# Hybrid decoder block on 8 cores: stores waited for at their readers, own tiles of a projection later in the order, first log decays on VectorE

**Profile.** The page is one execution under the profiler, slowest core; times in us unless marked ns, Lnnn a source line. Parts: engine busy times, 40 slices in busy tenths (PEclk is TensorE's granted clock), DMA queues, the critical chain, the costliest instruction groups (busy, mean ns, idle before and its releaser), DMA issues. The chain is left out here.

```text
span 916.5 us, 14224 instructions; the slowest of 8 cores (900.4 to 916.5 us)
## 1 busy us (share of the span) xinstructions
PE 787.3 (86%) x5534; PEld 700.0 (76%) x5546; DVE 514.1 (56%) x1063; ACT 353.7 (39%) x773; POOL 166.8 (18%) x167
## 2 busy tenths in 40 slices
PE   3899999999669999999999959658759858986598
PEld 2899988888458888888888849658659726775596
DVE  3554543334427766566545433996924648997681
ACT  3564532223124333333233126343233436763440
POOL 1000002722201101100000028201000113445320
PEclk9999999999879999999999979856957979999699
DMA  6544423333442553553553138001254659340361
GB/s 171 199 120 122 86 62 120 93 92 88 99 112 71 136 140 86 144 124 100 144 130 85 40 89 233 1 2 47 67 119 136 141 155 280 89 128 23 96 181 46
DMA packets 135027, 100.74 MB, mean 110 GB/s; under 512 B 14512, under 2 KB 123056, under 8 KB 134832
## 3 DMA queue, kind: packets, MB, share of 16 engines
q1 hardware_dynamic: 134960, 99.83, 41.4%
HBM read 72.03 MB, written 27.79 MB: 109 GB/s over the span
## 5 line engine op out<-in xcount | busy, mean ns | idle before, releaser
L58 PE MATMUL ap_ps<-ap_w_hi,h_hi 128*128 128x260 f32 (+1 forms) x400 | 133.9, 335 | 4.0 <-DVE ap_w_lo L406 2.5
L60 PE MATMUL ap_ps<-ap_w_hi,h_lo 128*128 128x260 f32 (+1 forms) x400 | 130.9, 327 | 0.0
L59 PE MATMUL ap_ps<-ap_w_lo,h_hi 128*128 128x260 f32 (+1 forms) x400 | 130.4, 326 | 0.0
L736 DVE SCALAR_TENSOR_TENSOR cp_acc<-cp_ps,taps,cp_acc 128x512 f32<-128x512 f32 (+2 forms) x96 | 72.0, 750 | 80.8 <-ACT cp_acc L675 78.6
L58 PE MATMUL cp_ps<-h_hi,cp_kv_hi 128*128 128x512 f32 x256 | 101.8, 398 | 10.8 <-DVE cp_kv_lo L725 10.8
L59 PE MATMUL cp_ps<-h_lo,cp_kv_hi 128*128 128x512 f32 x256 | 101.0, 394 | 0.0
L60 PE MATMUL cp_ps<-h_hi,cp_kv_lo 128*128 128x512 f32 x256 | 100.9, 394 | 0.0
L58 PEld LDWEIGHTS ap_ps<-ap_w_hi,h_hi 128*128 128x128 f32 x400 | 76.9, 192 | 10.7 <-DVE ap_w_lo L406 3.1
L60 PEld LDWEIGHTS ap_ps<-ap_w_hi,h_lo 128*128 128x128 f32 x400 | 76.7, 192 | 6.4
L59 PEld LDWEIGHTS ap_ps<-ap_w_lo,h_hi 128*128 128x128 f32 x400 | 76.9, 192 | 5.9
L58 PE MATMUL cp_ps_own<-h_hi,cp_own_hi 128*128 128x256 f32 (+1 forms) x224 | 65.6, 293 | 1.2 <-DVE cp_own_lo L725 1.2
(11 more groups left out here) (256 smaller groups left out, 1812.6 us busy)
## 6 DMA issues: line engine op xcount, KB each, us to landing
w_stage<-in_w_in SPq DMA_DIRECT2D x48, 512.0 KB, 6.0
ap_x_ring<-in_x SPq DMA_DIRECT2D x16, 512.0 KB, 5.1
k_s<-ap_x_ring SPq DMA_DIRECT2D x32, 256.0 KB, 2.8
a_s<-cp_out_t SPq DMA_DIRECT2D x32, 256.0 KB, 3.5
early_keys<-k_s SPq DMA_DIRECT2D x12, 512.0 KB, 12.9
v_s<-ap_v_out SPq DMA_DIRECT2D x16, 256.0 KB, 2.9
dl_K<-a_s SPq DMA_DIRECT2D x16, 256.0 KB, 6.1
dl_V<-a_s SPq DMA_DIRECT2D x16, 256.0 KB, 4.8
```

The source lines that it names most:

```text
L58: nc.tensor.matmul(out, w_hi, x_hi, start=first, stop=False)
L59: nc.tensor.matmul(out, w_hi, x_lo, start=False, stop=False)
L60: return nc.tensor.matmul(out, w_lo, x_hi, start=False, stop=last)
L736: nc.vector.scalar_tensor_tensor(part, bank(turn, back, start), taps[:, tap_tile(turn), TAPS - 1 - back:TAPS - back], part, ALU.mult, ALU. ...
```

**Old kernel.**

- time, median of 3 (range): 919.69 us (916.32 to 989.71)
- profiled execution, its own time: 918.25 us
- its span (slowest core; all cores 900.4 to 916.5): 916.5 us
- TensorE busy / VectorE / ScalarE / GpSimd: 86% / 56% / 39% / 18% of the span
- mean DMA rate: 110 GB/s
- granted TensorE clock, mean of the slowest core: 0.918 of full speed

**Task.**

```python
h = rms_norm(x, norm_w)
proj = h @ w_in
(qkv_a, z_a, a_in, b_in, q_b, k_b, v_b, z_b, gate_a, gate_b) = split(proj)
qkv_a = silu(causal_depthwise_conv(qkv_a, conv_w))      # 4 taps
q_a, k_a, v_a = split(qkv_a)
q_a, k_a = l2norm(heads(q_a)), l2norm(heads(k_a))
beta = sigmoid(b_in)
g = -exp(a_log) * softplus(a_in + dt_bias)              # log decays
o_a = chunk_gated_delta_rule(q_a, k_a, v_a, g, beta)    # branch A
y_a = (rms_norm(o_a, dn_norm_w) * silu(z_a)) @ w_out_a
o_b = diff_attention(rms_norm(q_b), rms_norm(k_b), v_b, lam)   # branch B
y_b = (rms_norm(o_b, da_norm_w) * (1 - LAMBDA_INIT) * silu(z_b)) @ w_out_b
y = sigmoid(gate_a) * y_a + sigmoid(gate_b) * y_b
return x + y @ w_out
```

**Modification.** Three things change. The semaphores of the stores of the two projections live in the kernel and not in a stage; the waits for them move from the ends of the two blocks to the engines of the next block that read or overwrite what was stored. The own turns begin eight kv turns later, so that the first eight turns are key turns alone and the last four are gate tiles alone; the two weight tiles loaded ahead are now the first two key tiles. VectorE makes the first pass's log decays, GpSimd the other three passes'.

```diff
-CHAN_FIRST = (WIDTH, 0)
+CHAN_FIRST = (WIDTH, WIDTH + P)
...
+class Stored:
+    def __init__(self, nc, ctx):
+        sem = lambda n: ctx.enter_context(nc.semaphore("stored_" + n))
+        self.norm, self.v, self.convs = ([sem(f"{n}{i}") for i in range(2)] for n in ("keys_queries", "values", "convs"))
+        self.rows = [sem(f"rows{i}") for i in range(4)]
+        self.norm_end, self.v_end = [(TT + OT) // 2 * 32] * 2, [TT // 2 * 16] * 2
+
+    def wait(self, sp, group, end):
+        for semaphore, count in zip(group, end):
+            sp.wait_ge(semaphore, count)
...
# attention projection, end of the sync program
-            for i in range(2):
-                sp.wait_ge(s_st[i], NORMED // 2 * 32)
-                sp.wait_ge(s_vst[i], TT // 2 * 16)
-            sp.wait_ge(s_taps, TAPS * 16)
...
# channel projection, order of the turns
+    OWN_LAST = 4
-    for j in range(KV * TG):
-        kv = Turn()
+    for j in range(KV * TG + OWN_LAST):
+        if j < KV * TG:
+            kv = Turn()
...
-        if j < OWN_TILES:
+        i = j - KV * TG - OWN_LAST + OWN_TILES
+        if i >= 0:
             own = Turn()
-            own.own, own.no, own.tile, own.group, own.width = True, j, j, None, OWN
+            own.own, own.no, own.tile, own.group, own.width = True, i, i, None, OWN
...
# channel projection, end of the sync program
-            for i in range(2):
-                sp.wait_ge(s_st[i], len(convs) // 2 * 16)
-            for i in range(ROWS):
-                sp.wait_ge(s_str[i], len(gate_rows) // ROWS * 16)
...
# channel projection, ScalarE, ahead of its turns
+            act.wait_ge(k.s_taps, TAPS * 16)
+            k.s_stored.wait(act, k.s_stored.norm, k.s_stored.norm_end)
+            k.s_stored.wait(act, k.s_stored.v, k.s_stored.v_end)
...
# delta stage, sync program
+            stored.wait(sp, stored.convs, stored.keys_end)
             load_k(0)
             load_k(1)
...
+            stored.wait(sp, stored.convs, stored.convs_end)
             load_v(0)
             load_v(1)
+            stored.wait(sp, stored.rows, stored.rows_end)
...
# delta stage, GpSimd
-            log_decay(0)
+            k.s_stored.wait(pool, k.s_stored.convs, k.s_stored.convs_end)
+            k.s_stored.wait(pool, k.s_stored.rows, k.s_stored.rows_end)
             nc.gpsimd.memset(Y[0][:, :, :], 0.0).then_inc(s_zero, 1)
+            log_decay(1)
             nc.gpsimd.memset(X[:, :, :], 0.0).then_inc(s_zero, 1)
-            log_decay(1)
...
# delta stage, VectorE, first
+            for i in STREAMS:
+                nc.vector.tensor_tensor(Lg[:, i], rows(gt[:, :]), cols(k.g[:, i, 0:Q]), ALU.mult).then_inc(s_lg0, 1)
...
# delta stage, TensorE
-                    pe.wait_ge(s_lg, upto(n, i))
+                    if n:
+                        pe.wait_ge(s_lg, upto(n - 1, i))
+                    else:
+                        pe.wait_ge(s_lg0, i + 1)
```

More of the change, by code:

```diff
@@ L242, in phase_attn_proj @@
         s_tr, s_hi, s_lo = sem("transposed"), sem("hi_ready"), sem("lo_ready")
-        s_st, s_vst = [sem("stored0"), sem("stored1")], [sem("v_stored0"), sem("v_stored1")]
-        s_x, s_taps = [sem(f"x{i}_loaded") for i in range(X_RING)], sem("taps_loaded")
+        s_st, s_vst, s_taps = k.s_stored.norm, k.s_stored.v, k.s_taps
+        s_x = [sem(f"x{i}_loaded") for i in range(X_RING)]
         s_xsq, s_xms, s_xrs, s_xn = sem("x_squared"), sem("x_mean_ready"), sem("x_rstd_ready"), sem("x_scaled")
@@ L555, in phase_chan_proj @@
     turns = []
-    for j in range(KV * TG):
-        kv = Turn()
-        kv.own, kv.no, kv.tile, kv.group, kv.width, kv.lead = False, j, j // TG, j % TG, NB, 0
-        kv.new_weights, kv.conv = kv.group == 0, True
-        turns.append(kv)
-        if j < OWN_TILES:
+    for j in range(KV * TG + OWN_LAST):
+        if j < KV * TG:
+            kv = Turn()
+            kv.own, kv.no, kv.tile, kv.group, kv.width, kv.lead = False, j, j // TG, j % TG, NB, 0
+            kv.new_weights, kv.conv = kv.group == 0, True
+            turns.append(kv)
+        i = j - KV * TG - OWN_LAST + OWN_TILES
+        if i >= 0:
             own = Turn()
-            own.own, own.no, own.tile, own.group, own.width = True, j, j, None, OWN
-            own.new_weights, own.conv = True, j < HEADS
+            own.own, own.no, own.tile, own.group, own.width = True, i, i, None, OWN
+            own.new_weights, own.conv = True, i < HEADS
             own.lead = LEAD if own.conv else 0
@@ L597, in phase_chan_proj @@
         s_krs, s_out = sem("key_factor"), sem("out_ready")
-        s_tanh, s_row, s_st, s_str = sem("tanh_ready"), sem("gate_ready"), [sem("stored0"), sem("stored1")], [sem(f"gate_stored{i}") for i in range(ROWS)]
+        s_tanh, s_row, s_st, s_str = sem("tanh_ready"), sem("gate_ready"), k.s_stored.convs, k.s_stored.rows
         block = ctx.enter_context(nc.Block())
@@ L643, in _ @@
                     sp.dma_start(z_s[r] if r < KV else g_s[r - KV], row[:, r % ROWS]).then_inc(s_str[r % ROWS], 16)
-            for i in range(2):
-                sp.wait_ge(s_st[i], len(convs) // 2 * 16)
-            for i in range(ROWS):
-                sp.wait_ge(s_str[i], len(gate_rows) // ROWS * 16)
+            k.s_stored.keys_end = [sum(v % 2 == i for v in range(number(convs, kv_units[HEADS * TG - 1]) + 1)) * 16 for i in range(2)]
+            k.s_stored.convs_end = [len(convs) // 2 * 16] * 2
+            k.s_stored.rows_end = [len(gate_rows) // ROWS * 16] * ROWS
         @block.gpsimd
@@ L906, in phase_delta @@
         s_zero, s_state, s_neg = sem("zeros_written"), sem("state_zeroed"), sem("neg_decay")
+        s_lg0 = sem("log_decay_first_pass")
         s_lg, s_dt, s_d = sem("log_decay"), sem("decay_summed"), sem("decay")
@@ L943, in load_v @@
                     sp.dma_start(V[:, n % PER, i], a_s[HEADS + i, n * NB:(n + 1) * NB, :].rearrange("(q p) d -> p q d", p=P)).then_inc(s_v[n], 16)
+            stored = k.s_stored
+            stored.wait(sp, stored.convs, stored.keys_end)
             load_k(0)
@@ L974, in log_decay @@
                 for i in STREAMS:
-                    if n:
-                        pool.wait_ge(s_dt, upto(n - 1, i))
+                    pool.wait_ge(s_dt, upto(n - 1, i))
                     nc.gpsimd.tensor_tensor(Lg[:, i], rows(gt[:, :]), cols(k.g[:, i, n * Q:(n + 1) * Q]), ALU.mult).then_inc(s_lg, 1)
@@ L1985, in build @@
         k.early_loads.semaphores(nc, ctx)
+        k.s_stored = Stored(nc, ctx)
+        k.s_taps = ctx.enter_context(nc.semaphore("taps_loaded"))
         k.s_chan = [ctx.enter_context(nc.semaphore(f"chan_w{i}_loaded")) for i in range(CHAN_RAW)]
```

**Outcome.** New time over old: 0.9935, so faster.

The change made the kernel faster by 0.65%: the ratio of the times is 0.9935, with a 95% interval of 0.9916 to 0.9954. The medians are 912.29 us, against 918.25 us before in the same comparison, so the gain is 6.0 us, 4.2 to 7.7 by the interval. Some executions of either kernel run 2 to 8% longer, with the cores of one die at a lower granted clock, and the ratios leave these out. A later comparison of the same two kernels, told among the experiments, gave 0.9908 (0.9878 to 0.9937), or 8.5 us.

What follows compares the result with a forecast made beforehand. Two ends of stages, where every engine stands until the last stores have landed, were taken to bound the kernel around the change. Sum: 919.7 - 4.5 (first end) - 8.2 (second end) + 1 (weight splits) = 908 us, range 902 to 915.

Steps and rivals of the forecast that it cites:

- The first end saves 4.5 us: Attention projection's end to channel projection's first weight split: without the wait for stores' landing, 6.9 us fall to about 2.4.
- The 6.9 us that the sum started from: First end before: from VectorE's last piece ending at 250.71 us to ScalarE's first weight split at 257.65.
- a term without a working: First end: about 2.4 us estimated to remain, for issuing the last stores and the engines' meeting.
- The higher clock that it thought possible: Behind the first end: TensorE starts sooner, its first turn perhaps at a higher clock, counted as nothing.
- The second end saves 8.2 us: Channel projection's end: a gate tile's short tail replaces the last convolution's chain, saving about 8.2 us.
- the 10.5 us that it started from: Second end before: from the last convolution's first tap at 533.38 us to the recurrence's stage at 543.87.
- the 2.3 us that were to remain: Second end: a gate's 0.36 us activation, a short VectorE step and a store's issue, about 2.3 us by estimate.
- The new order moves TensorE's work without adding to it: Channel projection: reordered turns move TensorE's work but don't shrink it; only 1 us is charged, for weight splits.
- 1 us for weight splits: Channel projection's four short turns at the end: splits of weights charged as 1 us lost.
- Log decays on VectorE bring almost nothing: Recurrence's stage start: TensorE's transposes wait for the keys' load, 8.5 us in, and that delay stays.
- Eight lone key turns: Channel projection: should just keep TensorE busy; if held by taps, norms and stores, lose 23 us, ending near 931.
- The later stages keep their lengths: Stages behind the channel projection: same lengths as before, only starting earlier.

**Why the prediction held, and which of its terms were off.**

The main cause of the gain: engines stop standing at two ends of stages. At the first, the end of the attention projection, 4.86 us shrink to 1.39 us, and at the second, the end of the channel projection, 9.77 us to 1.52 us, means of eight cores, 11.7 us together. About 4.1 us of that come back in the channel projection itself, where TensorE takes 277.4 us instead of 273.3 us. With the moved waits alone (stores waited for at their readers, all else as before) the kernel took 914.34 us for 919.45 us. With the new order of turns alone (a turn projects one tile, and the last turns are now gate tiles, with little work behind their matmuls) it took 915.97 us. That is 5.0 us and 2.0 us, together near the 6.0 and 8.5 us that the two comparisons of the full change gave. As means of all cores' spans, over the executions that the ratios count, the gains are 5.1, 1.9 and, in the later comparison of the full change, 7.6 us.

Point by point:

- *The first end saves 4.5 us, from the wait for the last stores' landing.* The mechanism is right: before, the channel projection began 0.56 us behind the last store's landing on every core, and after it begins 0.4 us behind the last store's issue, 2.4 to 3.8 us ahead of its landing. The size was off by 1.0 us. It measured 3.5 us. The 6.9 us that the sum started from were read on the slowest core, and there this wait was the longest of the eight: two cores had 6.9 and 6.5 us, the six others 3.9 to 4.7 us. What remains was over-estimated, at 2.4 us, a term without a working, for 1.4 us. The higher clock that it thought possible behind this end, and counted as nothing, did not come: TensorE begins at 0.50 of its clock before and after.
- *The second end saves 8.2 us, because only a gate's short tail follows the last projection.* It measured 8.2 us, by the two changes together. That the number is met is partly luck: the 10.5 us that it started from were again the slowest core's, for 9.8 us on the mean of the cores, and the 2.3 us that were to remain measured 1.5 us, and the two errors cancel. The moved waits alone took 1.9 us there and the order alone 6.8 us: most of this standstill was no landing of a last store, but the last convolution's own chain.
- *The new order moves TensorE's work without adding to it; 1 us for weight splits.* This is the term that was mis-sized: the projection grew by 4.1 us on the mean of the cores. About 1.5 us are the transposes of the last three convolution turns (12 of them, and the steps of transposes rose from 11.1 to 12.6 us). They were part of the tail that the second end's 8.2 us counted as saved, and they still have to be done, now before the last projection. Another 2.2 us are waits for the low part of the weights of own tiles (the query and gate tiles), from 1.2 to 3.4 us; VectorE makes this part when it splits a tile's weights. The 1 us had been charged for the four short turns at the end, and there it measured 1.0 us; the other waits came at the query tiles and right behind them, which the prediction didn't look at. With these weights split a turn earlier the waits moved to the transposes (2.2 us there) and the projection took 276.9 us: VectorE's program, with its waits for GpSimd, sets the pace in those turns, not the place of the split.
- *Log decays on VectorE bring almost nothing, since the keys' load ends later.* Right in the result, but the reason was read on the slowest core and held on three of the eight: there TensorE stood 0.3 to 1.1 us for the keys before, and on the five others it went from the sums of the decays to the keys without a wait. After, six cores waited for the keys, 0.2 to 3.0 us. With the decays back on GpSimd the way from the stage's start to the first transpose of keys was 7.54 us, against 7.26 and 7.83 us in the two profiles of the full change, means of the cores, and the transposes came behind the keys' load on all eight cores. The four decays themselves took 2.50 us on VectorE and 4.03 us on GpSimd. The Trainium skill, "GPSIMD Engine Reference", section "Engine selection", puts elementwise work with two inputs on VectorE, GpSimd being about twice as slow; here the ratio is 1.6, and with the keys' load behind it no gain shows.
- *Eight lone key turns (without an own tile beside them) keep TensorE busy; if their chain of taps and norms held them, they would cost 23 us.* They take 5.93 us each, with ScalarE waiting 2.21 us for TensorE, so this way to a slower kernel did not come about.
- *The later stages keep their lengths.* The attention stage took 118.8 and 119.8 us in two profiles after, 119.5 us before. The delta stage, which follows the channel projection, took 185.5 and 186.9 us behind its first transpose of keys, for 184.8 us, so 0.7 and 2.1 us of the gain went there; why is open.

The sum of forecast terms, 11.7 us, was thus 3 to 6 us too high, and most of it lies in the projection's growth and in the core that the first end was read from. What the waits cost at each end is a store's landing: with the order alone 2.2 us pass between the last gate's step and the next stage, where 0.8 us pass without the wait. At the first end the last store took 3.0 to 5.5 us from issue to landing, by core; at the second the last convolution's store of 256 KB took 2.3 us before, and the last gate's of 128 KB 1.7 us with the order alone. The Trainium skill, "DMA: Bandwidth & Descriptors", section "Anatomy of one DMA — SWDGE (gpsimd) path", gives a DMA a fixed cost of about 2.0 us, most of it in completion; the trace agrees in size at the second end, with these 2.3 and 1.7 us from issue to landing, and not at the first. The stores here are issued by the sync engine and not by GpSimd.

**What to carry to other kernels.**

A wait for stores belongs where the data is read or its buffer overwritten; at the end of a stage it costs every engine the landing, 1.4 to 3.5 us at the two ends here, means of the cores. More than that can hang on which work comes last: a turn with five steps on three engines behind its matmuls leaves 7 us of tail, a turn with an activation and one short step behind them 1.5 us. When a tail is counted as saved, take out of it what has to be done all the same, and read a wait on all cores before its length goes into a sum.

**What the runs showed of the hardware that was not expected.**

A standstill half as long did not spare TensorE the low clock at the projection's start. On the slowest core before it had stood 10.8 us and on the slowest after 5.3 us, and both begin at a granted clock of 0.50, the 1.2 GHz level, for over 4 us. At the start of the delta stage the shorter standstill did help, on every core. Before, TensorE came back from 6.2 to 7.6 us without a matmul, and all eight cores began at 0.50, for over 3 us. After, it came back from 2.3 to 2.5 us, and all eight began at 1.00, the 2.4 GHz level; five stayed there, and three fell to 0.50 after 1.0 to 1.5 us, for over 3 us. With the waits alone or the order alone, where TensorE had stood 4.1 to 5.2 us, all sixteen cores began at 0.50. The windows of the kernel before (stretch, its length, TensorE busy, granted clock, DMA share, GB/s):

```profile
260.00:262.00 2.00, 1.98 (x5) 0.50 0.85 218
262.00:264.00 2.00, 2.00 (x6) 0.50 0.72 113
...
545.00:547.00 2.00, 1.61 (x8) 0.50 0.85 242
```

and of the kernel after, the same places of its slowest core (core 2):

```profile
254.40:256.40 2.00, 1.99 (x5) 0.50 1.04 234
256.40:258.40 2.00, 2.00 (x6) 0.50 0.91 189
...
534.30:536.30 2.00, 1.94 (x17) 1.00 0.86 246
```

and of one of the three cores that fell, core 0 after, whose first matmul of the stage starts at 534.24:

```profile
534.20:536.20 2.00, 1.96 (x13) 0.81 0.70 167
536.20:538.20 2.00, 2.00 (x10) 0.50 0.70 173
```

A core that reaches the keys early can lose part of that again. On two cores of the kernel after, TensorE waited 2.5 and 3.0 us for the keys, and from the first transpose of keys to VectorE's first block transpose they took 20.3 us, where the six others took 18.7 us. On one of the two the windows show the wait (0.46 us of work in 2.90 us) and the lower clock behind it:

```profile
536.00:538.90 2.90, 0.46 (x5) 1.00 0.94 258
538.90:541.00 2.10, 2.08 (x15) 0.80 0.97 253
541.00:543.00 2.00, 2.00 (x12) 0.50 0.95 242
```

A third core waited 2.7 us and took 18.7 us, so such a wait does not always end so. In the other profiles five more cores took 20.3 us, behind waits of 2.5 to 3.1 us, and one took 18.7 us behind 3.2 us. The Trainium skill, "TensorE: Matmul & The Clock Gate", section "HAM oscillation — how this bites in real kernels", tells of waits for DMA that bring the clock down for the work behind them; these two cores agree, with 1.6 us each.
